# Hymba decode step on 8 cores: scale rows of ada by column quarters, rotated queries placed by transfers, float32 key parts grouped, packed final norm, new orders

### Which function is being tuned?

```python
mod = jnp.einsum('bd,de->be', jax.nn.silu(c), ada_w) + ada_b
shift, scale, gate = jnp.split(mod, 3, axis=-1)
h = rmsnorm(x, norm_w) * (1 + scale[:, None, :]) + shift[:, None, :]
z = jnp.einsum('btd,de->bte', h, w_in)
q_lat = rmsnorm(z[..., OFF_Q:OFF_KV], q_norm_w)
ckv = rmsnorm(z[..., OFF_KV:OFF_KR], kv_norm_w)
kr = rope(z[..., OFF_KR:OFF_GA], pos)
q = jnp.einsum('btq,qhd->bthd', q_lat, w_uq)
q_rope = rope(q[..., NOPE_DIM:], pos)
# attention: scores from q_nope, q_rope with k_nope = ckv w_uk and kr; values ckv w_uv; causal softmax
# pooling: trailing means over 2/4/8/16 positions of u, minus the token, a map per group, a scale
mixed = jnp.concatenate([att * jax.nn.silu(g_att), pool * jax.nn.silu(g_pool)], axis=-1)
x + gate[:, None, :] * jnp.einsum('bte,ed->btd', mixed, w_out)     # then the final rmsnorm
```

### What does the change do?

The eight scale tiles of ada hold four chunks of channels by 256 columns each, in place of one chunk by 1024 columns. After each pair of them, a quarter of the scale (two chunks of coef_a) is copied, turned by two small matmuls and kept, and the first items of each order are arranged for this. The key tile's four float32 matmuls for the rotary part (item xk) are an item apart from its three float32r matmuls (item x) and stand in groups. The rotated queries are kept and split as full tiles of 128 partitions, and 12 transfers (8 of SyncE's queue, 4 of GpSimd's) write them to the stack. The final sum of squares, its root and its reciprocal are done on 128 x 66 in place of 128 x 258, and four matmuls spread the result to PSUM. The page numbers are handled later, ScalarE, VectorE, GpSimd and TensorE get new orders, and the last stores have other sizes.

```diff
+YW = 66
+Y_LAST = {0: 0, 2: 1, 4: 3, 7: 5}
+Y_STRIPS = [(YW * g, min(YW * g, OWN + 2 - YW), min(YW, OWN + 2 - YW * g)) for g in range(4)]
...
 SP_ORDER = order("""
-    x0 x1 ada8 x2 x3 ada9 x4 x5 ada10 x6 x7 ada11 x8 x9 ada12 x10 x11 ada13 x12 x13 ada14 x14 x15 ada15 x16 x17 x18 x19 tab0 xo0 xo1 x20 x21 x22
-    x23 w0 rope_q0 x24 x25 x26 x27 x28 x29 x30 x31 w1 w2 late_tab0 w3 w4 w5 w6 w7 w8 w9 w10 w11 w12 w13 w14 w15 w16 w17 w18 w19 w20 w21 w22 w23
-    w24 w25 w26 u_out0 x_res0 s_out0 w27 w28 w29 w30 w31 w32 w33
+    x0 ada2 ada3 ada4 wkin0 x1 x2 ada5 ada6 ada7 ada8 x3 x4 x5 x6 x7 x8 x9 x10 ada9 ada10 ada11 ada12 x11 ada13 x12 x13 x14 x15 ada14 ada15 x16
+    x17 x18 x19 tab0 xo0 x20 x21 x22 x23 x24 x25 xo1 x26 x27 x28 x29 x30 w0 w1 rope_q0 x31 w2 w3 w4 w5 late_tab0 w6 w7 w8 w9 w10 w11 w12 w13
+    queries0 queries1 w14 w15 w16 w17 w18 w19 w20 w21 w22 w23 w24 w25 w26 w27 u_out0 x_res0 s_out0 w28 w29 w30 w31 w32 w33
 """)
 PE_ORDER = order("""
-    xs0 x0 xs1 ada8 x1 x2 x3 xs2 xs3 ada9 ada10 xs4 x4 x5 x6 xs5 x7 xs6 xs7 ada11 x8 xs8 xs9 x9 x10 xs10 ada12 ada13 spread_rms0 xs11 x11 ada14
...
+    ada0 ada1 turn0 ada2 ada3 turn1 xs0 x0 xk0 ada4 ada5 turn2 xs1 x1 xk1 ada6 ada7 xs2 xs3 x2 xk2 turn3 x3 xk3 ada8 x4 xk4 x5 xk5 ada9 xs4 xs5
+    xs6 xs7 x6 x7 xk6 ada10 ada11 xs8 xs9 ada12 xk7 x8 x9 xk8 xk9 xs10 xs11 x10 x11 xk10 xs12 xs13 x12 xk11 xs14 spread_rms0 xk12 ada13 ada14 x13
...
 """)
 POOL_ORDER = order("""
-    sq0 sq1 sq2 sq3 sq4 sq8 sq9 sq10 sq11 sq12 sq16 sq17 sq18 sq19 sq20 sq24 sq25 sq26 cache sq27 sq28 w3 kr_out ckv_out w4 w6 w8 w9 w10 w11 w12
-    w13 w14
+    sq0 sq1 sq2 sq3 sq4 sq8 sq9 sq10 sq11 sq12 sq16 sq17 sq18 sq19 sq20 sq24 sq25 sq26 sq27 sq28 cache w3 kr_out w4 w6 ckv_out w8 w9 w10 w11 w12
+    queries2 w13 w14
 """)
 MIDDLE = order("""
-    u0 s_new s_score0 max0 s_piece5 u1 gate0 max1 max2 u2 u3 max3 s_piece6 max4 max5 max6 max7 gate1 max8 max9 u4 max10 s_piece7 u5 max11 max12
...
+    s_new max0 u0 u1 max1 max2 s_score0 s_piece5 u2 s_piece6 max3 max4 max5 gate0 max6 s_piece7 max7 u3 u4 max8 max9 u5 max10 max11 gate1 max12
...
 """)
...
+    mods = [mod[:], r_pack[:].rearrange("p a b -> p (a b)")]
-    qr_hi = ql_hi
+    qr_hi, qr_lo = [x[:].rearrange("p n t -> p (n t)")[:, 0:2 * OWN].rearrange("p (a c) -> p a c", c=QW) for x in (ql_hi, ql_lo)]
...
+    def place_queries(eng, to, placed):
+
+        if to == 1:
+            eng.wait_ge(q_split, 2)
+        else:
+            eng.wait_ge(q_stacked, 2)
+        part = qr_lo if to == 1 else qr_hi
+        for i in range(4):
+            rows = q_stack[to * ROPE:(to + 1) * ROPE].rearrange("p j (n i) c -> p (j n) i c", i=4)
+            eng.dma_start(rows[:, :, i, :].bitcast(F32), part[i * ROPE:(i + 1) * ROPE].bitcast(F32)).then_inc(placed, 16)
...
+                if a < KC:
+                    first = D + (a // 2) * 256
+                    sp.dma_start(ada[a % ADA_SLOTS][:].rearrange("p (c n) -> p c n", c=GRP), ada_cols[:, GRP * (a % 2):GRP * (a % 2 + 1), first:first + 256]
+                                 ).then_inc(ada_in[a % ADA_SLOTS], 16)
+                else:
+                    sp.dma_start(ada[a % ADA_SLOTS][:], ada_cols[:, a % KC, 0:D]).then_inc(ada_in[a % ADA_SLOTS], 16)
...
             sp.dma_start(c_cols[:], t["c_cols"]).then_inc(c_in, 16)
+            load_ada(0)
+            load_ada(1)
...
             sp.dma_start(x_s[:], t["x_s"]).then_inc(xs_in, 16)
-            for a in range(ADA_SLOTS):
-                load_ada(a)
-            sp.dma_start(vecs[:], t["vecs"]).then_inc(vec_in, 16)
-            sp.dma_start(ident[:], t["ident"]).then_inc(vec_in, 16)
-            for a in range(ADA_SLOTS, KC):
-                load_ada(a)
-            sp.dma_start(wk_raw[:], t["w_key"].rearrange("(c p) n -> p c n", p=P)).then_inc(wk_in, 16)
             for kind, n in SP_ORDER:
+                if kind == "wkin":
+                    sp.dma_start(wk_raw[:], t["w_key"].rearrange("(c p) n -> p c n", p=P)).then_inc(wk_in, 16)
                 if kind == "x":
...
-                if c % 2:
-                    sp.dma_start(y_cols[:, c - 1:c + 1, :], y_out[:, c - 1:c + 1, :]).then_inc(out_done, 16)
-            sp.wait_ge(out_done, 16 * (3 + KC // 2))
+                if c in Y_LAST:
+                    first = Y_LAST[c]
+                    sp.dma_start(y_cols[:, first:c + 1, :], y_out[:, first:c + 1, :]).then_inc(out_done, 16)
...
+                if kind == "queries":
+                    place_queries(pool, n, pool_placed)
...
-                    act.activation(qr_hi[:, n, :], bank[:, 0:T], ACT.Copy).then_inc(qr_hi_ready, 1)
-                    for i in range(4):
-                        rows = bank[i * ROPE:(i + 1) * ROPE, 0:OWN].rearrange("p (j c) -> p j c", j=QJ)
-                        for to in (0, 2 * ROPE):
-                            last = act.activation(q_stack[to:to + ROPE, :, 4 * n + i, :], rows, ACT.Copy)
-                    last.then_inc(q_stacked, 1)
+                    act.activation(qr_hi[:, n::2, :], bank[:, 0:OWN].rearrange("p (j c) -> p j c", j=QJ), ACT.Copy).then_inc(q_stacked, 1)
...
-            act.activation(rstd_y[:], b_side[:, 0:T], ACT.Sqrt, scale=1.0 / D, bias=eps[:]).then_inc(y_sd, 1)
+            act.activation(y_pack[:], b_side[:, 0:YW], ACT.Sqrt, scale=1.0 / D, bias=eps[:]).then_inc(y_sd, 1)
...
-                    for i in range(4):
-                        rows = slice(i * ROPE, (i + 1) * ROPE)
-                        last = dve.tensor_tensor(q_stack[ROPE:2 * ROPE, :, 4 * n + i, :], bank[rows, 0:OWN].rearrange("p (j c) -> p j c", j=QJ),
-                                                 qr_hi[rows, n, 0:OWN].bitcast(F32).rearrange("p (j c) -> p j c", j=QJ), ALU.subtract)
+                    last = dve.tensor_tensor(qr_lo[:, n::2, :], bank[:, 0:OWN].rearrange("p (j c) -> p j c", j=QJ), qr_hi[:, n::2, :].bitcast(F32), ALU.subtract)
                     last.then_inc(q_split, 1)
...
+            dve.tensor_reduce(pick2[:], ident[:].rearrange("p (g r) -> p r g", g=GRP)[:, 0:2, :], AX.X, ALU.add).then_inc(strip_ready, 1)
...
-            dve.wait_ge(ada_used, KC)
-            dve.tensor_copy(mod[:], B[0][:, 0:256]).then_inc(mod_kept, 1)
-            dve.wait_ge(mod_turned, 1)
-            add_bias(coef_a, turned_view(B[0][:, 256:]), V_SCALE).then_inc(small_step, 1)
-            dve.wait_ge(small_step, 2)
-            dve.scalar_tensor_tensor(out=coef_a[:], in0=coef_a[:], scalar=1.0, in1=vecs[:, V_NORM:V_NORM + KC].unsqueeze(2).broadcast_to([P, KC, 2]),
-                                     op0=ALU.add, op1=ALU.mult).then_inc(coef_ready, 1)
...
+                if kind == "mc":
+                    dve.wait_ge(ada_used, 2 * n + 2)
+                    if n >= 2:
+                        dve.wait_ge(mod_turned, n - 1)
+                    dve.tensor_copy(mods[n % 2], B[n % 2][:, 0:256]).then_inc(mod_kept, 1)
+                if kind == "cf":
+                    pair = slice(2 * n, 2 * n + 2)
+                    dve.wait_ge(mod_turned, n + 1)
+                    dve.tensor_tensor(coef_a[:, pair, :], B[2][:, 4 * n:4 * n + 4].rearrange("p (c r) -> p c r", c=2),
+                                      vecs[:, V_SCALE + 2 * n:V_SCALE + 2 * n + 2].unsqueeze(2).broadcast_to([P, 2, 2]), ALU.add).then_inc(coef_step, 1)
+                    dve.wait_ge(coef_step, n + 1)
+                    dve.scalar_tensor_tensor(out=coef_a[:, pair, :], in0=coef_a[:, pair, :], scalar=1.0,
+                                             in1=vecs[:, V_NORM + 2 * n:V_NORM + 2 * n + 2].unsqueeze(2).broadcast_to([P, 2, 2]),
+                                             op0=ALU.add, op1=ALU.mult).then_inc(coef_ready, 1)
...
-            dve.reciprocal(rstd_y[:], rstd_y[:]).then_inc(rstd_y_ready, 1)
-            dve.wait_ge(rstd_y_ready, 1)
+            dve.reciprocal(y_pack[:], y_pack[:]).then_inc(y_pack_ready, 1)
+            dve.wait_ge(y_spread, 1)
             for c in range(KC):
                 emptied(dve, ("out", c))
-                dve.scalar_tensor_tensor(out=y_out[:, c, :], in0=y[:, c, :], scalar=vecs[:, V_FN + c:V_FN + c + 1], in1=rstd_y[:],
+                dve.scalar_tensor_tensor(out=y_out[:, c, :], in0=y[:, c, :], scalar=vecs[:, V_FN + c:V_FN + c + 1], in1=b_side[:, P:P + T],
                                          op0=ALU.mult, op1=ALU.mult).then_inc(y_out_ready, 1)
...
+                if a < KC:
+
+                    q = a // 2
+                    if q == 1 and a % 2 == 0:
+                        pe.wait_ge(xs_sd, 1)
+                    if q >= 2 and a % 2 == 0:
+                        pe.wait_ge(mod_kept, q - 1)
+                    for g in range(GRP):
+                        last = pe.matmul(B[q % 2][g * STRIP:(g + 1) * STRIP, 0:256], c_act[:, GRP * (a % 2) + g, :],
+                                         ada[a % ADA_SLOTS][:, g * 256:(g + 1) * 256], start=(a % 2 == 0), stop=(a % 2 == 1), skip_group_check=True)
+                    last.then_inc(ada_used, 1)
+                    return
...
```

(70 more changed lines are left out.)

122 lines of the change are left out of this document (62 added, 60 removed).

### What does the profiler show before the change?

The page is one execution under the profiler, slowest core; times in us unless marked ns, Lnnn a source line. Parts: engine busy times, 40 slices in busy tenths (PEclk is TensorE's granted clock), DMA queues, the critical chain, the costliest instruction groups (busy, mean ns, idle before and its releaser), DMA issues.

```text
span 376.3 us, 6444 instructions; the slowest of 8 cores (369.9 to 376.3 us)
## 1 busy us (share of the span) xinstructions
PE 301.5 (80%) x2439; PEld 226.1 (60%) x2439; DVE 219.1 (58%) x400; ACT 175.4 (47%) x368; POOL 119.4 (32%) x102
## 2 busy tenths in 40 slices
PE   2547999849787767868899999789999999599940
PEld 0013555725556656758867676567777776499930
DVE  2144574354786768865226667656677669655551
ACT  3034552067673585794512211646666665533410
POOL 2023324102500014415623421106887788200000
PEclk9999899857998999998999999799999999979995
DMA  6999899901873017624453334044300000005207
GB/s 182 296 274 297 270 242 287 301 14 57 271 199 111 3 30 240 159 78 113 116 165 111 92 99 150 4 106 66 109 3 1 2 0 0 0 2 165 60 0 112
DMA packets 41533, 45.03 MB, mean 120 GB/s; under 512 B 5344, under 2 KB 32096, under 8 KB 41248
## 3 DMA queue, kind: packets, MB, share of 16 engines
q1 hardware_dynamic: 40928, 40.71, 39.2%
q0 software_dynamic: 576, 3.93, 3.2%
HBM read 42.20 MB, written 2.43 MB: 119 GB/s over the span
## 4 chain that ended last, share of the span: by engine, by line
PE 36%; DVE 11%; ACT 6%; issue 5%; POOL 1%; DVEq 0%; ACTq 0%
PE bank L208 5%; PE bank L210 5%; PE bank L209 5%; DVE p_lo L1271 4%; PE bank L1759 3%; PE bank L1619 2%; PE bank L1621 2%; PE bank L1752 1%; PE bank L1748 1%; PE bank L1774 1%; PE bank L1750 1%; PE bank L1749 1%; PE bank L1713 1%; ACT w_hi L791 1%; DVE rden L1277 1%
## 5 line engine op out<-in xcount | busy, mean ns | idle before, releaser
L645 POOL TENSOR_TENSOR w_lo<-w_raw,w_hi 128x1024 fp32r<-128x1024 f32 x12 | 28.5, 2375 | 82.2 <-ACT w_hi L791 82.2
L695 POOL TENSOR_TENSOR dacc<-dacc,p_raw 128x512 f32<-128x512 f32 (+2 forms) x36 | 50.2, 1395 | 9.7 <-ACT p_hi L893 6.2
L1271 DVE TENSOR_TENSOR p_lo<-p_raw,p_hi 128x512 fp32r<-128x512 f32 (+2 forms) x40 | 40.2, 1023 | 17.0 <-ACT p_hi L893 16.4
L620 POOL TENSOR_TENSOR x_sq<-x_raw 128x512 f32<-128x512 f32 x20 | 22.2, 1121 | 72.2 <-DMA x_raw<-in_x_t 37.0
L208 PE MATMUL bank<-h_hi,w_hi 128*128 128x258 f32 (+4 forms) x112 | 35.6, 318 | 8.2 <-DVE w_lo L1116 3.4
L995 DVE TENSOR_TENSOR x_lo<-x_raw,x_hi 128x512 fp32r<-128x512 f32 x32 | 24.7, 793 | 22.5 <-ACT x_hi L704 22.4
L209 PE MATMUL bank<-h_lo,w_hi 128*128 128x258 f32 (+4 forms) x112 | 34.1, 305 | 0.0
L210 PE MATMUL bank<-h_hi,w_lo 128*128 128x258 f32 (+4 forms) x112 | 34.0, 304 | 0.0
L892 ACT ACTIVATE p_raw<-bank 128x512 f32<-128x512 f32 (+2 forms) x40 | 21.8, 544 | 25.0 <-PE bank L1752 24.8
L704 ACT ACTIVATE x_hi<-x_raw 128x512 fp32r<-128x512 f32 x32 | 18.9, 619 | 23.4 <-DMA x_raw<-in_x_t 23.3
L1204 DVE TENSOR_TENSOR macc<-macc,bank 128x512 f32<-128x512 f32 (+2 forms) x36 | 22.1, 613 | 13.1 <-PE bank L1621 11.4
(11 more groups left out here) (293 smaller groups left out, 765.4 us busy)
## 6 DMA issues: line engine op xcount, KB each, us to landing
ada<-in_ada_w SPq DMA_DIRECT2D x16, 512.0 KB, 8.3
x_raw<-in_x_t SPq DMA_DIRECT2D x32, 256.0 KB, 9.3
w_raw<-in_w_own SPq DMA_DIRECT2D x14, 512.0 KB, 4.6
w_raw<-in_ada_w SPq DMA_DIRECT2D x8, 512.0 KB, 3.9
w_raw<-in_w_out SPq DMA_DIRECT2D x8, 512.0 KB, 4.6
x_own<-in_x_own SPq DMA_DIRECT2D x2, 1024.0 KB, 9.9
out_y<-y_out SPq DMA_DIRECT2D x4, 258.0 KB, 6.7
out_ckv<-ckv POOLq DMA_DIRECT2D x1, 1024.0 KB, 9.9
```

The source lines that it names most:

```text
L620: pool.tensor_tensor(x_sq[e % SQ_SLOTS][:], raw[:], raw[:], ALU.mult).then_inc(x_sq_pool, 1)
L645: pool.tensor_tensor(w_lo[i % PART_SLOTS][:], w_raw[ENTRIES.index(name) % RAW_SLOTS][:], w_hi[i % PART_SLOTS][:].bitcast(F32), ALU.subtrac ...
L695: pool.tensor_tensor(dacc[:, j, :, c0:], dacc[:, j, :, c0:], unit_view(p_raw[u % 3], u), ALU.add).then_inc(den_added, 1)
L1271: dve.tensor_tensor(p_lo[n % 3][:, 0:size], p_raw[n % 3][:, 0:size], p_hi[n % 3][:, 0:size].bitcast(F32), ALU.subtract).then_inc(p_lo_read ...
```

### How fast was the old version?

| what | us |
|---|---|
| time before, median of 3 | 380.96 (380.64 to 397.52) |
| profiled execution, its time | 378.12 |
| span of its slowest core | 376.3 (cores 369.9 to 376.3) |
| PE busy | 301.5 (80%) |
| VectorE busy | 219.1 (58%) |
| ScalarE busy | 175.4 (47%) |
| GpSimd busy | 119.4 (32%) |
| moved | 45.03 MB, mean 120 GB/s |

### What happened to the run time?

Run time went down by 3.3%.

The kernel before took 380.8 us, the changed one 366.2 us (medians). The ratio is 0.967, with a 95% interval of 0.963 to 0.972: 12.5 us less. Ratios in this document leave out executions that ran in a slower state of the chip, so 12.5 us (from the ratio and 380.8 us) is less than the 14.6 us between the two medians. The forecast was 371 us, 10 us less.

A forecast was written before the change was run, and what follows sets the result against it. The kernel was taken as bound by turns: full DMA engines until 75 us, then TensorE held by its own work and its partners. Terms 5 + 3 + 1 + 1 = 10 us gave 371 us, range 363 to 379.

The forecast's parts named there:

- Opening: Start of the kernel: coef_a needs only pairs of ada tiles, so the first key tile comes some 9 us earlier; 5 us gained.
- Orders and grouping: Grouping the float32 matmuls and the new orders of the middle: 1 us gained, called the least certain term.
- Queries: Query stage: one copy and one subtraction per full tile plus transfers relieve ScalarE and VectorE; 4 less 1, so 3 us.
- End: Final norm: reciprocal falls from 1.77 to about 0.5 us, spread gives back about 0.4, earlier stores add the rest; 1 us.
- The attention units stay as they are: Attention units: claimed to be unchanged, with no term in the sum.

### Why was the prediction right in its sum and wrong in two of its terms?

The main cause of the 12.5 us is the new order of the engines' work together with the transfers of the queries: put on the kernel before, with its opening, its ungrouped float32 matmuls and its old final norm, these two took it to a ratio of 0.972, 10.5 us less. The orders alone gave 0.985, 5.8 us, and 10.4 us on the mean span of all cores. The other three parts share the 2 us that are left, which is inside the intervals. That they are so small is likely and not shown: in the profiled executions the median core came to the first attention unit 4.2 us later without them (243.3 against 239.1 us).

The forecast was 10 us less (371 us, range 363 to 379), from four terms. That the sum came near is in part luck: the opening, its largest term, did not do what was forecast, and the orders, in its least certain one, gave several times what was put. Term by term:

**Opening, 5 us, because the first key tile would come 9 us earlier. This step failed.** The first key matmul came 1.7 us earlier on the median core (27.4 to 25.7 us). (The 29.0 us of the forecast are the tile's first float32 matmul, which came at 27.2 us, 1.8 us earlier.) The forecast asked only when coef_a would be ready, and other things came later. The timeline of the slowest core:

```profile
20.85 0.16 DVE L1367 SCALAR_TENSOR_TENSOR coef_a<-coef_a,vecs 128x4 f32<-128x4 f32 x1
...
22.50 0.40 ACT L953 ACTIVATE wk_hi<-wk_raw,coef_a 128x128 fp32r<-128x128 f32 x1 [6.46 <-DMA wk_raw<-in_w_key]
...
25.86 0.35 DVE L1373 SCALAR_TENSOR_TENSOR wk_lo<-wk_raw,coef_a,wk_hi 128x128 fp32r<-128x128 f32 x1 [2.48 <-ACT wk_hi L953]
...
26.38 1.29 DVE L1026 TENSOR_TENSOR x_lo<-x_raw,x_hi 128x512 fp32r<-128x512 f32 x2
...
27.21 0.77 PE L214 MATMUL bank<-x_hi,wk_hi 128*128 128x512 f32 x1 [4.68 <-DVE x_lo L1026]
```

The first part of coef_a was ready at 21.0 us. The key weights, queued behind five scale tiles and an x tile, landed at 22.5 us. Then the low part of the first x tile, for which TensorE waited, began only at 26.4 us, as VectorE's list has the second key weights and the page numbers ahead of it. On the eight cores 3.3 to 5.3 us lie between the landing of the weights and that item. Another wait of the opening cost nothing: the sample's small tile x_s now loads behind two scale tiles, and TensorE's first matmul began at 11.9 us instead of 4.8 (slowest cores), but behind it TensorE stood on every core until further scale tiles had landed.

The last key matmul did come 5.6 us earlier, so the number looks right, but most of it has another cause: with the orders alone, where the first key matmul came 1.6 us later than before, the last still came 4.8 us earlier. How much the opening adds to the orders is not settled. With the new orders and the old opening the last key matmul came at 108.8 us in one profiled execution and at 111.5 us in another; with the new opening it came at 107.8 to 108.8 us in three. Within the new scheme the quarters must be interleaved with the key tiles: with all quarters loaded first the first key matmul came at 32.5 us and the kernel lost 7.2 us of its gain.

**Orders and grouping, 1 us. This term was mis-sized.** The grouping is worth 1.2 us by the ratios (0.970 with it undone, 0.967 with it), which is inside the intervals, and the last key matmul came 0.8 us later without it. The orders are worth 5.8 us alone, and the forecast counted those of the middle only. They act in two places. In the key stage they take out a ring of waits: ScalarE made the squares of the own tokens behind the kept keys, which waited for VectorE and that for TensorE, while TensorE waited 3.58 us for the first square (3.6 us on all eight cores); its next key tile began at 86.3 us, and at 79.2 us with the new orders (core 1). This could be read ahead of the run: the waits of TensorE in that stretch name the squares, and ScalarE's list has them behind the kept keys. The forecast saw that TensorE was held by its partners there and at a clock of 0.72, and did not ask which item of which list held it. The second place is the head of the query stage: from the last key matmul to the first query copy 33.0 us before and 28.6 us after. With only the squares moved ahead the key stage of the profiled execution ended 3.8 us earlier, and this second stretch grew from 33.0 to 37.1 us, as four of eight cores ran it at a granted clock of 0.73 to 0.75. Over eight executions the mean span of all cores fell by 2.8 us, but the time, which the slowest core sets, was 0.997 of that before. On a core of that execution the clock fell from 0.99 at 108 to 112 us to 0.50 at 112 to 116 us (1.2 GHz), behind a wait of TensorE of 2.7 us, and again from 124 us on, for which no cause is shown. The Trainium skill, "TensorE: Matmul & The Clock Gate", section "HAM oscillation — how this bites in real kernels", says that pauses between bursts of matmuls put the engine back to half rate; this trace agrees for the first fall. The kernel before has the same wait and falls to 0.57 behind it, so the moved squares did not cause that one.

**Queries, 3 us. The mechanism held and the size nearly.** With the copies put back into the changed kernel it lost 3.8 us, and the stretch from the first query copy to the last maximum grew from 88.3 to 93.4 us. TensorE then waited 6.2 us for the split of the queries on every core, in place of 1.5. What the forecast did not say is that this holds only with the new orders. On the old ones the transfers gave 0.998: the gates were done 5.8 us earlier, then TensorE waited 4.9 us (3.7 to 5.6 on seven cores) for transfers that stood in SyncE's queue behind weight loads. The new orders in their turn need the transfers: put alone on the kernel before they make that same stretch 94.8 us long, where it was 90.8 us, with the same wait of 6.2 us.

**End, 1 us. The term was mis-sized inside.** The reciprocal fell from 1.77 to 0.57 us as forecast (about 0.5). The spread was put at 0.4 us and takes 1.07 us on five cores and 1.87 to 1.94 us on the three (3, 5 and 7) whose granted clock was 0.50 to 0.60 there. From the start of the last square of y to that of the first normalised tile it takes 3.5 us before and 3.0 us after (medians over cores): 0.5 us for the packed norm. From the issue of the last store to the end of the span it takes 5.6 us before and 3.4 us after, but 5.9 us in the kernel with only the grouping undone, whose stores are the same as the changed kernel's; so that part is no gain of the change. On the reciprocal itself: the Trainium skill, "VectorE: DVE Perf Modes", section "First, the fixed hardware budget", describes it as an iterative divide; it took 1.77 us on the 258 columns on which a scalar_tensor_tensor takes about 0.41 (8 in 3.28 us), which fits that.

**The attention units stay as they are.** Right: 67.0 and 66.5 us.

What stays open is the slowest core. The median core gained 16.1 us and the slowest 11.1 us in the profiled executions, as the last key matmul comes at 104.3 to 113.9 us on the eight cores after the change. The late core 7 moved 189 GB/s in the first 25 us and the early core 6 229 GB/s, and their granted clocks differ later, but no run isolated either.

### What carries over to other kernels?

When each engine follows a fixed list, look in a stretch where all engines are half idle for rings: the item that ends the wait of the bottleneck, and what stands ahead of it in its own engine's list without being needed for it. Parts of such a change do not add up: here the stall taken out alone gave 0.997 and the transfers alone 0.998, and all orders and the transfers fitted together gave 0.972. Look at the mean over the cores beside the time: a gain that most cores keep can be hidden by the slowest. When an opening is rearranged, follow every operand of the first tile through every list: here the key weights landed last, and the low part of the first x tile stood 3.3 to 5.3 us more behind other items of VectorE.

### What did the runs show of the hardware?

- The float32 products that spread the packed row (four of 128x128 by up to 66 columns) took 1.07 us with their weight loads at full clock and 1.87 us at a granted clock of 0.60. The reciprocal saved 1.20 us by going from 258 to 66 columns, so by themselves these two pay only at full clock.
- The same code on the cores of one execution ended the key stage up to 9.6 us apart (104.3 and 113.9 us), and with only the squares moved, cores at a granted clock of 0.73 to 0.75 took 38.8 to 38.9 us from the last key matmul to the first query copy, where others of the same execution took 33.9 to 34.0 at 0.96 to 0.97.
- From the issue of the last store to the end of the span, 3.4 to 5.9 us passed for the same stores in different executions.
